# Two-layer decoder trunk with routed experts: the job loop turned by half a step, its gate and up weights loaded in two halves

## The chip, the cores and the metric

One Trainium2 chip, one core. The metric is the device time of one execution in microseconds (us). The profile is one profiled execution on the same chip; times of single instructions and waits come from it.

## What is computed

Two layers, each an attention and recurrence part followed by a mixture of experts. The change touches the experts alone. For 256 tokens x (1024 wide), each token is given two of 32 experts, with weights; every expert is a gated two-matrix product of inner width 256, in float32:

```python
combine = (jax.nn.one_hot(expert_id, N_EXPERTS, dtype=f32) * e_w[..., None]).sum(1).astype(dt)
h = jax.nn.silu(jnp.einsum('nd,edf->nef', xt, w_gate)) * jnp.einsum('nd,edf->nef', xt, w_up)
y = jnp.einsum('nef,ne,efd->nd', h, combine, w_down)
```

## The kernel before

Tokens are sorted by expert into `xs` (1024 x 512 slots and padding). An expert works on a window of 64 slots: the first 31 experts (0 to 30) are written out one after the other ("static" experts, `step(e)`); the last expert, and each further window of an expert that has more than 64 tokens, is a **job**. How many jobs there are depends on the data, so they run in a loop with a count read from memory (`jobs_i`, made on VectorE by `make_jobs`), on each engine its own `Fori` loop. `jobs_i` holds first the window starts of the jobs, then their experts, then the count and the number of jobs of the layers before.

For one expert or job: ScalarE copies the window (`xw`, L1545, in the job loop L1586). TensorE makes gate and up over 8 chunks of the model width (`gate_up`, L1169; 32 matmuls in the profile, 16 for a half). ScalarE applies silu (L1536), VectorE multiplies (`gate_times_up`, L2180), TensorE turns h (`turn_h`, L1174), ScalarE copies it back (`copy_hT`, L1539), TensorE makes the down product (L1179), ScalarE copies the result (`copy_y`, L1548), TensorE turns it (`turn_result`, L1185), and VectorE stores it into `ysT` (`store`, L2183). After the last job the results are turned back (L1283) and combined (L1293), and VectorE adds them to x (L2231).

In `step(e)` the static experts overlap: between the two halves of gate and up of expert e stand turn_h of e-1 and the turned result of e-2, and behind them the down of e-1. The job loop has no such overlap: a job runs from its window to its stored result, then the next begins. At the head of the job loop stand eight matmuls on a constant (`spin(0, 0, 4)`, L768). Ahead of the loop TensorE turns the result of expert 30 (`finish_y(NEX - 1)`, with NEX = 31) and waits until it is stored.

The weights of an expert are three loads of 1024 KB (gate, up, down), issued by SP in program order on one queue. Static experts have five places, three of them slots of `ring`. All jobs use slot 2 (`JOB_SLOT`): SP issues a job's gate and up when the gate and up of the job before are done (`job["gu_done"]`), and its down when the down of the job before is done. The first job's loads are issued when expert 27, the last in slot 2, is done.

A `Signal` is a semaphore with a count per layer and a credit that is given at the start; the signals in `job` are counted on over both layers (`before` is the number of jobs of earlier layers, `lay` the layer, `g = before + it`).

## Time and profile before

| | |
|---|---|
| median of 3 runs | 916.18 us (913.98 to 918.61) |
| profiled execution | 915.86 us, its span 913.8 us |
| TensorE (PE) busy | 842.7 us, 92% of the span |
| VectorE (DVE), ScalarE (ACT) busy | 293.8 us, 265.5 us |
| layer 0: start of the job loop's gate and up | 422.81 us from the span's start |
| layer 1: start of the job loop's gate and up | 858.88, 870.29 and 881.54 us |

How to read the rows: times are us from the span's start, then a duration in us. PE is TensorE's matmuls, PEld its weight loads (they overlap), SPq is SP issuing a transfer, L12 is a line of the kernel. In square brackets is how long the engine had been idle before, and what ended it. The chain of waits follows back from the last instruction what released each piece; "issue" in it is time in which the engine waited for nothing that the profile shows.

### The profile page before, as it was taken

What the parts mean: (1) busy time and instruction counts of PE and PEld (TensorE: products, weight loads), DVE (VectorE), ACT (ScalarE), POOL (GpSimd) and SP (SyncE); (2) the same over time, 40 slices, a digit from 0 to 9 for tenths busy, and PEclk for the clock granted to TensorE, in tenths of its full rate; (3) what the DMA queues carried; (4) which work ended last, traced back from release to release, by engine and by line L of the source; (5) the groups of instructions that cost most, each with busy time, mean ns of one, the idle gap of its engine ahead of it and who ended that gap; (6) DMA issues with size and microseconds to landing.
All of it is one profiled execution on the core that took longest, in us unless ns stands there. A gap on an engine that the chain in (4) does not pass through costs nothing. (4 is left out here: it accounts for less than half of the span.)

```text
span 913.8 us, 14726 instructions
## 1 busy us (share of the span) xinstructions
PE 842.7 (92%) x4990; PEld 491.7 (54%) x4990; DVE 293.8 (32%) x843; ACT 265.5 (29%) x710; POOL 74.0 (8%) x79
## 2 busy tenths in 40 slices
PE   7999999999999988887999999999999998888877
PEld 6654876555545444444574577656554554434434
DVE  2238784441321111111213778444232111111102
ACT  3134472322222322221303437221232322222111
POOL 1180000040000000000009000004000000000000
PEclk9999999999999999999999999999999999999999
DMA  8992302738999999994629321264799999999451
GB/s 278 290 276 94 138 4 92 281 134 320 422 420 420 421 420 421 421 421 183 199 95 296 109 94 46 93 236 179 281 423 420 420 422 420 420 420 422 192 210 46
DMA packets 65769, 248.94 MB, mean 272 GB/s; under 512 B 22553, under 2 KB 26361, under 8 KB 40356
## 3 DMA queue, kind: packets, MB, share of 16 engines
q1 hardware_dynamic: 64700, 244.81, 68.6%
q0 software_dynamic: 432, 1.59, 0.8%
q10 hardware_dynamic: 568, 1.65, 0.5%
q8 instruction: 41, 0.67, 0.3%
q14 instruction: 28, 0.23, 0.1%
HBM read 246.97 MB, written 2.63 MB: 273 GB/s over the span
## 5 line engine op out<-in xcount | busy, mean ns | idle before, releaser
L1169 PE MATMUL PS<-ring,arena 128*64 128x256 f32 x1344 | 168.6, 393 | 20.4 <-DMA ring<-in_moe_w_up 18.9
L1169 PEld LDWEIGHTS PS<-ring,arena 128*64 128x64 f32 x1344 | 89.5, 135 | 99.6 <-DMA ring<-in_moe_w_up 34.4
L2183 DVE COPY arena<-PS 128x512 f32 x66 | 45.7, 692 | 268.4 <-PE PS L1185 268.4
L794 PE MATMUL PS<-ring,arena 128*128 128x512 f32 (+2 forms) x320 | 112.3, 508 | 0.0
L794 PEld LDWEIGHTS PS<-ring,arena 128*128 128x128 f32 x320 | 56.0, 189 | 50.1 <-issue 42.8
L1179 PE MATMUL PS<-ring,arena 128*64 128x512 f32 x336 | 79.4, 593 | 1.8 <-ACT arena L1539 1.8
L1536 ACT ACTIVATE arena<-PS 128x128 f32<-128x128 f32 x66 | 18.3, 277 | 156.5 <-PE PS L1169 156.5
L2180 DVE TENSOR_TENSOR arena<-arena,PS 128x128 f32<-128x128 f32 x66 | 19.0, 288 | 127.1 <-ACT arena L1536 127.1
L1169 PE MATMUL PS<-arena 128*64 128x256 f32 x384 | 49.4, 397 | 10.1 <-DMA arena<-in_moe_w_up 6.8
L1539 ACT ACTIVATE arena<-PS 128x128 f32<-128x128 f32 x66 | 18.3, 277 | 129.3 <-PE PS L1174 129.3
L1169 PE MATMUL PS<-keep,arena 128*64 128x256 f32 x384 | 48.5, 393 | 4.2 <-DMA keep<-in_moe_w_up 4.2
L1548 ACT ACTIVATE arena<-PS 128x512 f32<-128x512 f32 x66 | 39.4, 597 | 39.0 <-PE PS L1179 38.9
L1545 ACT ACTIVATE arena<-arena 128x512 f32 x60 | 38.0, 634 | 30.0 <-issue 28.2
L1179 PE MATMUL PS<-arena 128*64 128x512 f32 x192 | 45.1, 591 | 0.0
L1169 PEld LDWEIGHTS PS<-arena 128*64 128x64 f32 x384 | 27.1, 135 | 32.7 <-issue 21.2
L1185 PE MATMUL PS<-cst,arena 128*128 128x128 f32 x264 | 40.0, 274 | 5.0 <-ACT arena L1548 5.0
L1179 PEld LDWEIGHTS PS<-ring,arena 128*64 128x64 f32 x336 | 23.4, 135 | 33.3 <-issue 26.9
L1169 PEld LDWEIGHTS PS<-keep,arena 128*64 128x64 f32 x384 | 25.5, 134 | 25.8 <-DMA keep<-in_moe_w_up 7.7
L1313 ACT ACTIVATE arena<-PS 128x512 f32<-128x512 f32 (+5 forms) x50 | 25.6, 526 | 45.1 <-PE PS L1075 27.4
L1185 PEld LDWEIGHTS PS<-cst,arena 128*128 128x128 f32 x264 | 30.5, 140 | 10.7 <-ACT arena L1548 10.7
L1036 PE MATMUL PS<-ring,arena 128*128 128x512 f32 x80 | 36.2, 599 | 0.0
L721 POOL TENSOR_SCALAR arena<-arena,cols 128x256 f32<-128x256 f32 x32 | 31.0, 969 | 52.1 <-DVE arena L1679 48.9
(325 smaller groups left out, 1008.7 us busy)
## 6 DMA issues: line engine op xcount, KB each, us to landing
ring<-in_moe_w_gate SPq DMA_DIRECT2D x42, 1024.0 KB, 17.6
ring<-in_moe_w_up SPq DMA_DIRECT2D x42, 1024.0 KB, 19.7
ring<-in_moe_w_down SPq DMA_DIRECT2D x42, 1024.0 KB, 16.1
arena<-in_moe_w_down SPq DMA_DIRECT2D x24, 1024.0 KB, 17.8
ring<-in_w_in SPq DMA_DIRECT2D x6, 2048.0 KB, 9.8
keep<-in_moe_w_gate SPq DMA_DIRECT2D x12, 1024.0 KB, 17.2
keep<-in_moe_w_up SPq DMA_DIRECT2D x12, 1024.0 KB, 19.6
arena<-in_moe_w_gate SPq DMA_DIRECT2D x12, 1024.0 KB, 20.2
```

Of the source, the lines that this page charges most:

```text
L721: link(pool.tensor_scalar((both if j == 0 else tap)[:, k, :], conv_in[:, 2 * i + k, j:j + SEQ], w, None, ALU.mult))
L794: ins = pe.matmul(bank(use)[:, at0:at0 + b - a], xT[:, m, c * P:(c + 1) * P], w[:, m, a - o:b - o], start=(m == 0), stop=(m == KM - 1))
L1036: m = pe.matmul(bank(use), yT_b[i][:, c * P:(c + 1) * P], w_out_view(half)[:, 3 + i, :], start=(i == 0), stop=(i == 4))
L1169: ins = pe.matmul(PS[k * WIN:(k + 1) * WIN, u % 3, 0:FE], xw[u % 3][:, m, :], w[:, :, m, k:FE:2], start=(m == 0), stop=(m == KM - 1))
L1179: ins = pe.matmul(PS[k * WIN:(k + 1) * WIN, 4 + u % 3, :], hT[:, f, :], w[:, f, k * 512:(k + 1) * 512], start=(f == 0), stop=(f == 1))
L1185: ins = pe.transpose(PS[:, 7, j * P:(j + 1) * P], yw[u % 3][:, j * P:(j + 1) * P], ident)
L1313: ins = act.activation(dst, src, ACT.Copy, **kw)
L1536: return act.activation(sg, PS[:, u % 3, 0:P], ACT.Silu)
L1545: act.activation(xw[u % 3], xs[:, :, bass.ds(o, WIN)], ACT.Copy).then_inc(xw_ready.sem, 1)
L1548: return act.activation(yw[u % 3], PS[:, 4 + u % 3, :], ACT.Copy)
L2180: return dve.tensor_tensor(h, sg, PS[:, u % 3, P:2 * P], ALU.mult)
L2183: return dve.tensor_copy(ysT[:, :, bass.ds(o, WIN)].rearrange("p (k j) n -> p k j n", k=2), PS[:, 7, :].rearrange("p (j k n) -> p k j n", ...
```

## The change

The job loop is turned by half a step on all engines. An iteration starts with gate and up of its job, and only then the result of the item in front of it (the last static expert in the first iteration, the job before in the others) is turned on TensorE, between gate and up and turn_h. The result of the last job is turned and stored behind the loop. For that the result of expert 30 goes out of the static part (`finish_y(NEX - 1)`, `y_copy(NEX - 1, ...)` and `stored(NEX - 1)`), `y_copied`, `yT_full` and `y_stored` of the static experts count to NEX - 1, the jobs' own signals take over from there with one more per layer (`g + lay`), the jobs' results use the buffer and bank of expert 30 (`JOB_Y`), and `jobs_i` has one entry more, the window of expert 30, ahead of the jobs' windows. The spin at the loop's head and the waits ahead of the loop are gone. The gate and up weights of a job are loaded in two halves of the model width (rows 0 to 3 and 4 to 7 of the 8 chunks), each half with a transfer of 512 KB for gate and one for up; a half is issued when the same half of the job before is done, and TensorE waits for each half by itself.

```diff
                 with sp.Fori(0, n_jobs) as it:
-                    q = lay * NE + job_entry(sp, 1, it, NE - 1)
-                    wait_job(sp, "gu_done", before + it)
-                    load_gate_up(q, w_gu(JOB_SLOT), job["gu_landed"].sem)
+                    q = lay * NE + job_expert(sp, it)
+                    for half, (left, landing) in enumerate((("gu1_done", "gu1_landed"), ("gu_done", "gu2_landed"))):
+                        rows_of = slice(half * (KM // 2), (half + 1) * (KM // 2))
+                        wait_job(sp, left, before + it)
+                        for k, name in enumerate(("moe_w_gate", "moe_w_up")):
+                            sp.dma_start(w_gu(JOB_SLOT)[:, k, rows_of],
+                                         t[name].rearrange("l e (p m) f -> (l e) p m f", m=KM)[q][:, rows_of])\
+                                .then_inc(job[landing].sem, 16)
                     wait_job(sp, "y_full", before + it)
                     load_down(q, w_dn(JOB_SLOT), job["dn_landed"].sem)
...
                 finish_down(NEX - 1)
-                finish_y(NEX - 1)
-
-                pe.wait_ge(y_copied.sem, y_copied.at(lay, NEX))
-                pe.wait_ge(y_stored.sem, y_stored.at(lay, NEX))
-                pe.wait_ge(hT_ready.sem, hT_ready.at(lay, NEX))
-                settle(pe)
+
                 with pe.Fori(0, n_jobs) as it:
                     g = before + it
-                    spin(0, 0, 4)
                     wait_job(pe, "xw_ready", g + 1)
-                    wait_job(pe, "gu_landed", g + 1, 32)
-                    gate_up(JOB, w_gu(JOB_SLOT), range(KM)).then_inc(job["gu_done"].sem, 1)
+                    wait_job(pe, "gu1_landed", g + 1, 32)
+                    gate_up(JOB, w_gu(JOB_SLOT), range(KM // 2)).then_inc(job["gu1_done"].sem, 1)
+                    wait_job(pe, "gu2_landed", g + 1, 32)
+                    gate_up(JOB, w_gu(JOB_SLOT), range(KM // 2, KM)).then_inc(job["gu_done"].sem, 1)
+                    wait_job(pe, "y_copied", g + lay + 1)
+                    pe.wait_ge(y_stored.sem, y_stored.at(lay, NEX - 1))
+                    wait_job(pe, "y_stored", g + lay)
+                    turn_result(JOB_Y).then_inc(job["yT_full"].sem, 1)
                     wait_job(pe, "h_ready", g + 1)
+                    pe.wait_ge(hT_ready.sem, hT_ready.at(lay, NEX))
                     turn_h().then_inc(job["hT_full"].sem, 1)
                     wait_job(pe, "hT_ready", g + 1)
                     wait_job(pe, "dn_landed", g + 1, 16)
-                    down(JOB, w_dn(JOB_SLOT)).then_inc(job["y_full"].sem, 1)
-                    wait_job(pe, "y_copied", g + 1)
-                    wait_job(pe, "y_stored", g)
-                    turn_result(JOB).then_inc(job["yT_full"].sem, 1)
-
-
-                pe.wait_ge(y_stored.sem, y_stored.at(lay, NEX))
-                wait_job(pe, "y_stored", before + n_jobs)
+                    down(JOB_Y, w_dn(JOB_SLOT)).then_inc(job["y_full"].sem, 1)
+
+                done = before + n_jobs + lay
+                wait_job(pe, "y_copied", done + 1)
+                wait_job(pe, "y_stored", done)
+                turn_result(JOB_Y).then_inc(job["yT_full"].sem, 1)
+
+                wait_job(pe, "y_stored", done + 1)
                 pe.sem_inc(slot_left.sem, 1)
...
-                y_copy(NEX - 1, NEX - 1)
-
-                act.wait_ge(h_ready.sem, h_ready.at(lay, NEX))
-                act.wait_ge(y_full.sem, y_full.at(lay, NEX))
                 settle(act)
                 with act.Fori(0, n_jobs) as it:
                     g = before + it
-                    o = job_entry(act, 0, it, NSLOT)
+                    o = job_window(act, it)
                     wait_job(act, "gu_done", g)
                     act.activation(xw[JOB], xs[:, :, bass.ds(o, WIN)], ACT.Copy).then_inc(job["xw_ready"].sem, 1)
+                    act.wait_ge(y_full.sem, y_full.at(lay, NEX))
+                    act.wait_ge(yT_full.sem, yT_full.at(lay, NEX - 3))
+                    wait_job(act, "y_full", g)
+                    wait_job(act, "yT_full", g + lay)
+                    copy_y(JOB_Y).then_inc(job["y_copied"].sem, 1)
                     wait_job(act, "gu_done", g + 1)
+                    act.wait_ge(h_ready.sem, h_ready.at(lay, NEX))
                     wait_job(act, "h_ready", g)
                     silu(JOB).then_inc(job["sg_ready"].sem, 1)
                     wait_job(act, "hT_full", g + 1)
-                    wait_job(act, "y_full", g)
                     copy_hT().then_inc(job["hT_ready"].sem, 1)
-                    wait_job(act, "y_full", g + 1)
-                    wait_job(act, "yT_full", g)
-                    copy_y(JOB).then_inc(job["y_copied"].sem, 1)
+
+                wait_job(act, "y_full", before + n_jobs)
+                wait_job(act, "yT_full", before + n_jobs + lay)
+                copy_y(JOB_Y).then_inc(job["y_copied"].sem, 1)
...
-                    o = job_entry(dve, 0, it, NSLOT)
+                    o = window_in_front(dve, it)
                     wait_job(dve, "sg_ready", g + 1)
                     gate_times_up(JOB).then_inc(job["h_ready"].sem, 1)
-                    wait_job(dve, "yT_full", g + 1)
-                    wait_job(dve, "y_stored", g)
+                    wait_job(dve, "yT_full", g + lay + 1)
+                    wait_job(dve, "y_stored", g + lay)
                     store(o).then_inc(job["y_stored"].sem, 1)
+
+                o = window_in_front(dve, n_jobs)
+                wait_job(dve, "yT_full", before + n_jobs + lay + 1)
+                wait_job(dve, "y_stored", before + n_jobs + lay)
+                store(o).then_inc(job["y_stored"].sem, 1)
```

In the kernel after, lines have moved by 8 to 22: gate_up is L1182 there, turn_h L1187, down L1192, turn_result L1198. TensorE, from the entry of the job loop on, before (L1260 is the loop, L526 the jobs' waits, L768 the spin):

```order
L1260 UNCONDITIONAL_BRANCH [waits hT_ready,y_copied,y_stored]
L768 MATMUL PS<-cst 128x256 x4
L526 ISA
L526 REGISTER_ALU [waits job_xw_ready]
L1169 MATMUL PS<-ring,arena 64x256 [waits job_gu_landed]
L1169 MATMUL PS<-ring,arena 64x256 x15
L526 REGISTER_ALU
L1174 MATMUL PS<-cst,arena 128x128 [waits job_h_ready]
L526 REGISTER_ALU [waits job_hT_ready]
L1179 MATMUL PS<-ring,arena 64x512 [waits job_dn_landed]
L1179 MATMUL PS<-ring,arena 64x512 x3
L1185 MATMUL PS<-cst,arena 128x128 [waits job_y_stored,job_y_copied]
```

TensorE at the same place, after (L1268 is the loop, L534 the jobs' waits):

```order
L1268 UNCONDITIONAL_BRANCH
L1268 ISA
L534 REGISTER_ALU [waits job_xw_ready]
L1182 MATMUL PS<-ring,arena 64x256 [waits job_gu1_landed]
L1182 MATMUL PS<-ring,arena 64x256 x7
L1182 MATMUL PS<-ring,arena 64x256 [waits job_gu2_landed]
L1182 MATMUL PS<-ring,arena 64x256 x7
L534 ISA
L534 REGISTER_ALU [waits y_stored,job_y_copied]
L1198 MATMUL PS<-cst,arena 128x128 [waits job_y_stored]
L1198 MATMUL PS<-cst,arena 128x128 x3
L534 REGISTER_ALU
L1187 MATMUL PS<-cst,arena 128x128 [waits hT_ready,job_h_ready]
```

The spin and the three waits at the branch are gone, gate and up have a wait ahead of each half, and the turned result (L1185, now L1198) has moved from behind down to between gate and up and turn_h. (A matmul of this list is two in the profile.)

SP in the job loop, before (L600 gate and up, L603 down):

```order
L526 ISA
L600 ISA [waits job_gu_done]
L600 DMA ring<-in_moe_w_gate 128x2048
L600 DMA ring<-in_moe_w_up 128x2048
L603 DMA ring<-in_moe_w_down 128x2048 [waits job_y_full]
```

SP in the job loop, after (L679 gate and up, L611 down):

```order
L534 ISA
L679 ISA [waits job_gu1_done]
L679 DMA ring<-in_moe_w_gate 128x1024
L679 DMA ring<-in_moe_w_up 128x1024
L679 ISA [waits job_gu_done]
L679 DMA ring<-in_moe_w_gate 128x1024
L679 DMA ring<-in_moe_w_up 128x1024
L611 DMA ring<-in_moe_w_down 128x2048 [waits job_y_full]
```

Two loads have become four of half the size, the first two of them behind a wait for the first half only.

ScalarE in the job loop, before (L1586 the window, L1536 silu, L1539 hT, L1548 the result):

```order
L1586 ISA [waits job_gu_done]
L1586 ACTIVATE arena<-arena 128x512
L526 REGISTER_ALU
L1536 ACTIVATE arena<-PS 128x128 [waits job_h_ready,job_gu_done]
L1539 ACTIVATE arena<-PS 128x128 [waits job_y_full,job_hT_full]
L1548 ACTIVATE arena<-PS 128x512 [waits job_yT_full,job_y_full]
```

ScalarE at the same place, after (L1596 the window, L1562 the result, L1550 silu, L1553 hT):

```order
L1596 ISA [waits job_gu_done]
L1596 ACTIVATE arena<-arena 128x512
L1598 REGISTER_ALU [waits y_full]
L534 ISA [waits job_y_full,yT_full]
L1562 ACTIVATE arena<-PS 128x512 [waits job_yT_full]
L534 REGISTER_ALU
L1550 ACTIVATE arena<-PS 128x128 [waits job_h_ready,h_ready,job_gu_done]
L1553 ACTIVATE arena<-PS 128x128 [waits job_hT_full]
```

The copy of the result has moved from the loop's end to between the window and silu, where it is the result of the item in front.

## Rows read from the trace of the kernel before

**Rows 1.** The chain of waits, layer 1: start us, us, what

```profile
696.11 1.58 issue
...
742.45 26.23 DMA ring<-in_moe_w_up
...
854.51 0.61 ACT arena L1548
855.16 0.66 PE PS L1185 x4
855.82 1.17 issue
...
863.38 6.87 DMA ring<-in_moe_w_up
870.29 3.87 PE PS L1169 x32
...
881.54 3.87 PE PS L1169 x32
```

**Rows 2.** The timeline of all engines, layer 0, around the job loop's entry

```profile
403.24 0.38 SPq L600 DMA_DIRECT2D ring<-in_moe_w_up  x1
...
415.71 0.27 ACT L1539 ACTIVATE arena<-PS 128x128 f32<-128x128 f32 x1
...
416.45 1.94 PE L1179 MATMUL PS<-ring,arena 128*64 128x512 f32 x8
...
422.81 3.86 PE L1169 MATMUL PS<-ring,arena 128*64 128x256 f32 x32
```

**Rows 3.** The timeline of all engines, layer 1, job loop

```profile
839.25 0.38 SPq L600 DMA_DIRECT2D ring<-in_moe_w_up  x1
...
851.78 0.27 ACT L1539 ACTIVATE arena<-PS 128x128 f32<-128x128 f32 x1
...
852.53 1.94 PE L1179 MATMUL PS<-ring,arena 128*64 128x512 f32 x8
...
855.49 0.64 ACT L1586 ACTIVATE arena<-arena 128x512 f32 x1 [0.38 <-issue]
...
858.88 3.84 PE L1169 MATMUL PS<-ring,arena 128*64 128x256 f32 x32
...
862.94 0.34 SPq L600 DMA_DIRECT2D ring<-in_moe_w_gate  x1
...
863.42 0.33 PE L1174 MATMUL PS<-cst,arena 128*128 128x128 f32 x1 [0.69 <-DVE arena L2180]
...
864.20 1.94 PE L1179 MATMUL PS<-ring,arena 128*64 128x512 f32 x8 [0.45 <-ACT arena L1539]
...
866.83 0.66 PE L1185 MATMUL PS<-cst,arena 128*128 128x128 f32 x4 [0.69 <-ACT arena L1548]
...
867.45 1.97 PE L768 MATMUL PS<-cst 128*128 128x256 f32 x8
```

**Rows 4.** Landings: the up load issued at 839.25, then the one at 403.24

```profile
ring<-in_moe_w_up SPq DMA_DIRECT2D x1, 1024.0 KB, 13.0
...
ring<-in_moe_w_up SPq DMA_DIRECT2D x1, 1024.0 KB, 12.9
```

**Rows 5.** Landings: the gate load issued at 862.94, the up load at 863.38

```profile
ring<-in_moe_w_gate SPq DMA_DIRECT2D x1, 1024.0 KB, 4.8
...
ring<-in_moe_w_up SPq DMA_DIRECT2D x1, 1024.0 KB, 6.9
```

**Rows 6.** Windows: stretch, its length, busy of each engine, PEclk, DMA share, GB/s

```profile
422.00:423.00 1.00, 1.00 (x7) 0.62 (x7) 0.00 (x0) 0.00 (x0) 0.00 (x0) 1.00 1.05 412
619.00:620.00 1.00, 1.00 (x3) 0.78 (x3) 0.88 (x6) 0.00 (x0) 0.00 (x0) 0.50 0.94 393
854.00:858.00 4.00, 2.13 (x13) 1.36 (x10) 0.69 (x1) 1.24 (x2) 0.00 (x0) 1.00 0.01 2
```

**Rows 7.** SP's waits, 440 to 700 us: us in total, times, longest

```profile
SPq L600 <- PE PS L794: 25.0, 1, 25.0
```

More of the change, by code:

```diff
@@ L92 @@
 JOB = NEX % 3
+JOB_Y = (NEX - 1) % 3
 C128 = [("ident", 128), ("before", 128), ("causal", 256), ("after", 256), ("iota", 512),
@@ L344, in trunk @@
         jt = carve(NJOB, NE)
-        jobs = carve(2 * NJOB + 2)
+        jobs = carve(2 * NJOB + 3)
         extra_gu = carve(2, KM, FE)
@@ L355, in trunk @@
         offs_i = sb("offs_i", [1, NE], I32)
-        jobs_i = sb("jobs_i", [1, 2 * NJOB + 2], I32)
+        jobs_i = sb("jobs_i", [1, 2 * NJOB + 3], I32)
         jobs_before = sb("jobs_before", [1, 1])
@@ L455, in trunk @@
         y_full = Signal("y_full", NEX, credit=2)
-        y_copied = Signal("y_copied", NEX, credit=3)
-        yT_full = Signal("yT_full", NEX, credit=3)
-        y_stored = Signal("y_stored", NEX, credit=1)
+        y_copied = Signal("y_copied", NEX - 1, credit=3)
+        yT_full = Signal("yT_full", NEX - 1, credit=3)
+        y_stored = Signal("y_stored", NEX - 1, credit=1)
         jobs_made = Signal("jobs_made", 1)
@@ L462, in trunk @@
         job = {n: Signal(f"job_{n}", 0, credit=c) for n, c in
-               (("gu_landed", 0), ("dn_landed", 0), ("xw_ready", 0), ("gu_done", 1), ("sg_ready", 0), ("h_ready", 1),
-                ("hT_full", 0), ("hT_ready", 0), ("y_full", 1), ("y_copied", 0), ("yT_full", 0), ("y_stored", 1))}
-        credited = [*evacuated, x_new, gu_done, h_ready, hT_ready, y_full, y_copied, yT_full, y_stored, slot_left, job["gu_done"], job["h_ready"],
-                    job["y_full"], job["y_stored"]]
+               (("gu1_landed", 0), ("gu2_landed", 0), ("dn_landed", 0), ("xw_ready", 0), ("gu1_done", 1), ("gu_done", 1),
+                ("sg_ready", 0), ("h_ready", 1), ("hT_full", 0), ("hT_ready", 0), ("y_full", 1), ("y_copied", 1),
+                ("yT_full", 1), ("y_stored", 1))}
+        credited = [*evacuated, x_new, gu_done, h_ready, hT_ready, y_full, y_copied, yT_full, y_stored, slot_left, job["gu1_done"], job["gu_done"],
+                    job["h_ready"], job["y_full"], job["y_copied"], job["yT_full"], job["y_stored"]]
         def is_filled(lay, use):
@@ L516, in job_counts, with job_window, window_in_front, job_expert @@
         def job_counts(eng):
-            return (eng.value_load(jobs_i[0:1, 2 * NJOB:2 * NJOB + 1], min_val=1, max_val=NJOB),
-                    eng.value_load(jobs_i[0:1, 2 * NJOB + 1:2 * NJOB + 2], min_val=0, max_val=NJOB * DEPTH))
-        def job_entry(eng, column, it, most):
-            return eng.value_load(jobs_i[0:1, bass.ds(it + column * NJOB, 1)], min_val=0, max_val=most)
+            return (eng.value_load(jobs_i[0:1, 2 * NJOB + 1:2 * NJOB + 2], min_val=1, max_val=NJOB),
+                    eng.value_load(jobs_i[0:1, 2 * NJOB + 2:2 * NJOB + 3], min_val=0, max_val=NJOB * DEPTH))
+        def job_window(eng, it):
+            return eng.value_load(jobs_i[0:1, bass.ds(it + 1, 1)], min_val=0, max_val=NSLOT)
+        def window_in_front(eng, it):
+            return eng.value_load(jobs_i[0:1, bass.ds(it, 1)], min_val=0, max_val=NSLOT)
+        def job_expert(eng, it):
+            return eng.value_load(jobs_i[0:1, bass.ds(it + NJOB + 1, 1)], min_val=0, max_val=NE - 1)
         def wait_job(eng, name, g, unit=1):
@@ L2200, in _ @@
                 gated(1, 1)
-                for e in range(NEX):
+                for e in range(NEX - 1):
                     stored(e)
@@ L2209, in _ @@
                         n_jobs, before = job_counts(dve)
[L2211 removed]
+                dve.wait_ge(y_stored.sem, y_stored.at(lay, NEX - 1))
                 settle(dve)
```

16 lines of the change are left out of this document (8 added, 8 removed).

## Prediction

> **What bounds the kernel now.** I read the chain of waits first, because only what lies on it can shorten the run. In both layers the 31 static experts run against their weight stream: late in layer 1 the chain is one weight transfer of 26.23 us after another [rows 1]. That stretch is not touched by the change. Behind it stand the places that are. From the last static expert to the first job the chain goes copy of the result (0.61), its turning (0.66), 1.17 in which TensorE waits for nothing but the store of that result and the loop's entry, then eight spin matmuls, all before gate and up can start [rows 1]. From job to job it is one transfer of 6.87 between two gate-and-up pieces that start at 870.29 and 881.54 [rows 1]: the next job's weights go into the same slot, so their load is issued only after the last gate-and-up matmul. Then I read the timeline of both job loops for the steps in between [rows 2, 3], then the landings [rows 4, 5]. Gate and up run on TensorE once in layer 0's loop (422.81) and three times in layer 1's (858.88, 870.29, 881.54) [rows 1 to 3], so there are four jobs, two entries, and two transitions from job to job.
>
> **Entry, both layers.** TensorE is done with the last static down at 854.47 (852.53 + 1.94) and starts gate and up at 858.88: 4.41 us. In layer 0 it is 418.39 to 422.81: 4.42 us [rows 2, 3]. After the change neither the result's copy, turning and store nor the spin stands there. What else could be late?
> The window copy of ScalarE: it was behind the result's copy; now it follows the last hT copy, which ends at 852.05, and with the 0.38 of loop entry and the 0.64 of the copy itself [rows 3] it is done at 853.07, before 854.47. In layer 0, 415.98 + 1.02 = 417.0, before 418.39 [rows 2].
> The first job's weights: the up load issued at 839.25 lands 13.0 later, at 852.25; in layer 0 403.24 + 12.9 = 416.14 [rows 2 to 4]. Both are 2.2 us early, and SP has two more issues there at 0.44 each (862.94 to 863.38 is the spacing of two [rows 1, 3]), which lie behind a backlog of 13 us.
> The loop entry of TensorE itself: nothing shows it without waits. Where a job's turning ends and the loop jumps back, the spin starts at 867.45, before the turning's modelled end at 867.49 [rows 3], so a branch behind queued matmuls costs 0. ScalarE's exposed entry costs 0.38 [rows 3]. A piece of 1.58 us in which TensorE stood with no visible wait is on the chain at 696.11 [rows 1]; that is the far end. I take 0.1, near the branch on TensorE, since eight down matmuls are queued ahead of it. Gain: 4.41 + 4.42 - 0.2 = **8.6 us** (5.7 to 8.8).
> What comes early in layer 0 shifts all of layer 1: the first expert load there (SP's L600) stands 25.0 us behind a TensorE product of that layer (L794) [rows 7], so the weight stream of layer 1 starts earlier by the same amount.
>
> **From job to job, layer 1 only.** Take T as the start of a job's gate and up. Before: T to T is 11.41 and 11.25, together 22.66 [rows 1, 3].
> TensorE's own work after the change: gate and up 3.84 (858.88 to 862.72), 0.70 until turn_h (863.42), until down 0.78 (864.20), down 1.94 (866.14) [rows 3]: 7.26. The turned result (0.66 [rows 3]) is put into the 0.70 in which TensorE waits for silu and product; its cover is exactly that wait and it costs 0 to 0.1 per job. If the cover were gone it would cost 0.66. On ScalarE the result's copy now waits for the previous down, and behind it stand silu and the hT copy; that down is over when gate and up begin, so the copy (0.61) lies beside them. On VectorE the store comes behind the gate product and only the next turning, a job later, waits for it. The spin of jobs two and three (1.97 at 867.45 [rows 3]) ended before the weights came: taking it out gives nothing by itself.
> The weights: half one is free when half of gate and up is done (1.94 of 3.87), the issue follows a product's end by 0.22 (862.72 to 862.94), so at T + 2.16. On an empty queue the first 1024 KB landed 4.8 after its issue and the whole 2048 KB 7.3 (863.38 + 6.9 - 862.94) [rows 1, 3, 5]. Half one is 1024 KB in two transfers: T + 7.0, at most 0.44 more for its second issue, against 7.26 needed. Half two follows in the same queue: T + 2.16 + 7.3 = T + 9.5, against 7.26 + 1.94 = 9.2 needed: a wait of 0.3. In the second transition the previous down load (1024 KB) stands ahead in the queue. By the rate of 412 GB/s, taken from the stretch with w_in's shorter pieces of 2 KB per row [rows 6] (the halves have 4 KB, the whole 8 KB), a job's 3072 KB take 7.6, so the second transition is limited by the stream about as much as by TensorE: 0.3 more at most. I take 0.5 for both: 2 x 7.26 + 0.5 = 15.0, gain 22.66 - 15.0 = **7.6 us**. Best end: no wait, 14.5, gain 8.1. Worst end: half two's second transfer, issued at T + 4.5, needs the 6.9 of an up load that shares with another: T + 11.4, a wait of 2.2 each time, gain 3.7.
> Two whole loads landed after 7.3 where the first alone took 4.8, so what a transfer costs besides its bytes is not paid twice in a row [rows 1, 3, 5]. A rule of the Trainium skill speaks against the split all the same: DMA: Bandwidth & Descriptors (section Rules for kernel authors) wants 1 MiB or more per transfer and small ones merged, and its section Anatomy of one DMA puts a fixed 2.0 us on each transfer besides bytes at 436 GB/s. By that, as an estimate, four halves one after the other are 4 x (2.0 + 1.2) = 12.8 us where two whole loads are 8.8, and the transitions would gain nothing. By it the trace's two loads should have taken 8.8, and they took 7.3; rival (c) prices it from rows.
>
> **Tail.** After the last down, copy, turning and store stay where they were; the loop's exit on each engine falls under down's 1.94. I take 0.1 in all for turned results that don't fit their cover (0 to 0.4).
>
> **Sum.** 8.6 + 7.6 - 0.1 = 16.1. The profiled execution took 915.86, so 899.8; the median of the runs is 0.3 higher, so **900.1 us**.
>
> **Rivals.**
> (a) The weights stay the bound in the transitions: half two lands late by the 2.2 above. For it: the queue also carries down, and two more issues stand in SP's order. Against it: the queue is idle until half one is issued, as its slot frees 1.96 earlier. Gain 3.7 in place of 7.6: **904**.
> (b) The entry is not free: the 1.58 piece without a visible wait [rows 1] appears at both entries, which spin and store have hidden. Gain less by 3: **903**.
> (c) Each half pays what a transfer costs besides its bytes, one after the other. From the rows that is 4.8 - 2.5 = 2.3 (1024 KB at 412 GB/s are 2.5), so four pieces of 512 KB take 4 x (2.3 + 1.3) = 14.4, half two lands at T + 16.6, and a transition is 16.6 - 1.94 = 14.6 against 11.3: the transitions lose 2 x 14.6 - 22.66 = 6.5, and the entries' 8.6 go back: **914**. Against it stands the 7.3 for two loads, which this would put at 9.6. It is the Trainium skill's rule above.
> (d) The split does not do what it says: SP issues in order, and if half one's issue waits behind something, the transitions stay as they are. Against it: SP has nothing left between the down issue of one job and the next job's gate-and-up. Only the entries gain: **907.6**.
> (e) Slower: without the spins the clock of TensorE falls to its lower level in the job loops. It did at 619 to 620, where 0.50 (1.2 of 2.4 GHz) was granted [rows 6], after the small router products. Price: a job is 3.84 + 0.66 + 0.33 + 1.94 = 6.8 us of TensorE, doubled over four jobs +27: **927**. It decides the sign once some 16 us of TensorE work run at the lower level. Against it: at 854 to 858 TensorE was busy 2.13 of 4.00 and had 1.00 [rows 6], and the new loop leaves it about 0.5 idle in 7.5. The Trainium skill has this mechanism as a rule: TensorE: Matmul & The Clock Gate (section HAM oscillation) tells of a kernel in which each wait for a DMA throttled the clock again. Here TensorE waited for each job's weights and the clock stayed, so the trace so far goes against it.
>
> **How the numbers follow.** The forecast, 898 to 902, has 0.69; (a) 0.12; (b) 0.07; (c), (d) and (e) 0.03 each; 0.03 stays for what I don't see. The low-clock stretch before the expert work of layer 1 may also fall a little differently on matmuls, about 1 us either way, and the runs of before lie from 913.98 to 918.61. So the range goes from 897 to 904.5: it holds the forecast, (a) and (b), and leaves out the others. A change of 0.5% (4.6 us) is about what a measurement of this kernel can tell from none. Faster by more than that: forecast, (a), (b), (d) and most of the rest, 0.93. Within: (c) and a little, 0.04. Slower: (e), 0.03.
>
> **What would show it.** In the changed kernel's trace: gate and up of the first job start within 0.4 of the last static down's end in both layers, with no piece of spin there. Between the starts of gate and up of two jobs in layer 1, about 7.5. The turning of the result stands between gate-and-up and turn_h with no more than 0.1 of added idle time. TensorE waits, if at all, between the two halves of gate and up, on the up load, for 0.2 to 0.4. The granted clock stays at 1.00. A wait of 1 us or more before the first half would say that half one is late; one of 2 before the second half is (a); 1.2 or more before the first job is (b).

## The result, and the profile after

The changed kernel took 915.52 us (median of 20 runs, 907.55 to 922.79), the kernel before 921.85 (20 runs, 913.98 to 929.48) beside it. The ratio is 0.9928 [0.9908, 0.9948]: 6.6 us faster (4.8 to 8.5), where 16.1 were predicted. The three runs of before that stood ahead of the prediction (median 916.18) were at the low end of what it does: 5.7 of the 15.4 us between the forecast of 900.1 and the 915.52 are that, and from here on ratios count. The profiled execution of after is its longest run, a slow one (span 920.8, mean granted clock 0.970), so only its steps in the job loops are used, which add up to the same in e5, e8 and e11 below, and not its span.

**The entries.** The timeline of after, layer 0 (start us, us, engine, line; in brackets the idle time before and what ended it):

```profile
422.85 0.64 ACT L1596 ACTIVATE arena<-arena 128x512 f32 x1 [0.36 <-issue]
...
422.96 1.94 PE L1192 MATMUL PS<-ring,arena 128*64 128x512 f32 x8
...
424.73 3.79 PE L1182 MATMUL PS<-ring,arena 128*64 128x256 f32 x32
```

The last static down ends at 424.90 and gate and up stand right at it; their modelled start even lies 0.17 ahead. ScalarE's window copy was done at 423.49. In before 4.42 lay between [rows 2]. From the last static down's start to the turning back of the results behind the loop, layer 0 takes 11.58 (422.96 to 434.54), where before took 15.98 (416.45 to 432.43): 4.40 gained.

**Layer 1.** The same timeline of after, layer 1:

```profile
866.16 1.94 PE L1192 MATMUL PS<-ring,arena 128*64 128x512 f32 x8
...
867.93 3.80 PE L1182 MATMUL PS<-ring,arena 128*64 128x256 f32 x32
...
870.12 0.34 SPq L679 DMA_DIRECT2D ring<-in_moe_w_gate  x1
870.56 0.37 SPq L679 DMA_DIRECT2D ring<-in_moe_w_up  x1
871.65 0.65 PE L1198 MATMUL PS<-cst,arena 128*128 128x128 f32 x4
...
871.91 0.33 SPq L679 DMA_DIRECT2D ring<-in_moe_w_gate  x1
...
872.34 0.38 SPq L679 DMA_DIRECT2D ring<-in_moe_w_up  x1
872.42 0.33 PE L1187 MATMUL PS<-cst,arena 128*128 128x128 f32 x1
...
876.24 2.04 PE L1182 MATMUL PS<-ring,arena 128*64 128x256 f32 x16 [1.11 <-DMA ring<-in_moe_w_up]
...
879.29 2.04 PE L1182 MATMUL PS<-ring,arena 128*64 128x256 f32 x16 [1.00 <-DMA ring<-in_moe_w_up]
...
885.44 2.03 PE L1182 MATMUL PS<-ring,arena 128*64 128x256 f32 x16 [0.70 <-DMA ring<-in_moe_w_up]
...
887.99 2.03 PE L1182 MATMUL PS<-ring,arena 128*64 128x256 f32 x16 [0.51 <-DMA ring<-in_moe_w_up]
...
891.92 1.94 PE L1192 MATMUL PS<-ring,arena 128*64 128x512 f32 x8 [0.87 <-DMA ring<-in_moe_w_down]
...
896.46 2.83 PE L1297 MATMUL PS<-cst,arena 128*128 128x128 f32 x15 [1.09 <-DVE arena L2200]
```

These rows answer to [rows 3]. The entry is as in layer 0: down's start to gate and up is 1.77 where it was 6.35, a gain of 4.58. The jobs start at 867.93, 876.24 and 885.44, so the two transitions take 8.31 and 9.20, 17.51 where they took 22.66: 5.15 gained. But TensorE waits for weights at every half of the second and third job, 3.32 in all, and 0.87 for the last down's, so from the last job's start to the turning back it takes 11.02 (885.44 to 896.46) in place of 9.59 (881.54 to 891.13): 1.43 lost. Layer 1 together: 30.30 for 38.60, 8.30 gained; both loops 12.70.

The chain of waits of after answers to [rows 1] (start us, us, what):

```profile
866.23 1.87 PE PS L1192 x8
868.10 3.65 PE PS L1182 x32
...
872.34 6.91 DMA ring<-in_moe_w_up
...
884.78 7.10 DMA ring<-in_moe_w_down
...
896.46 5.35 PE PS L1297 x32
```

The piece of 1.17 without a visible wait, the copy and the spin are gone from the entry, which is down and then gate and up. Transfers are still on the chain behind it: half two's up load, issued at 872.34, lands 6.91 later, and the last job's down load, issued when the down before it is done, 7.10 later.

**What gave the rest back** is not in the job loops. It is the start of layer 1, where VectorE makes the first product of the layer and TensorE waits for it. Timeline of before, then its window from 452 to 460 (stretch, its length, busy of each engine, granted clock, DMA share, GB/s):

```profile
451.87 1.29 DVE L1659 TENSOR_TENSOR arena<-PS,g 128x512 f32<-128x512 f32 x2 [1.30 <-issue]
...
453.39 7.17 PE L807 MATMUL PS<-arena,ring 128*128 128x256 f32 x32 [1.48 <-DVE arena L1659]
```

```profile
452.00:460.00 8.00, 6.61 (x31) 5.84 (x32) 1.64 (x4) 2.17 (x7) 0.87 (x4) 1.00 0.22 84
```

and of after, the same two groups (L1675 and L820 there) and the same window:

```profile
458.00 1.29 DVE L1675 TENSOR_TENSOR arena<-PS,g 128x512 f32<-128x512 f32 x2 [5.31 <-issue]
...
459.51 9.18 PE L820 MATMUL PS<-arena,ring 128*128 128x256 f32 x32 [5.50 <-DVE arena L1675]
```

```profile
452.00:460.00 8.00, 2.45 (x17) 2.10 (x16) 2.36 (x5) 3.82 (x12) 0.87 (x4) 0.80 0.48 185
```

VectorE is back at the head of its layer loop and waits for nothing that the profile shows for 5.31 us, 1.30 before. TensorE waits 4.02 longer (5.50 for 1.48), and then its 32 matmuls take 9.18 for 7.17, as the granted clock has fallen meanwhile (0.80 in the window, before 1.00). Together 6.0. So 12.7 less 6.0 leaves 6.7, and 6.6 were measured.

### The profile page after: what moved, and what is told of

The parts are those of the page before. It is cut to its first block and busy times, and to the rows that moved or that the text cites. A ratio compares the mean times of both kernels' runs of the same rounds, so it can differ in the third digit from the quotient of the medians.

```text
span 920.8 us, 14819 instructions
## 1 busy us (share of the span) xinstructions
PE 853.7 (93%) x4958; PEld 501.8 (54%) x4958; DVE 294.0 (32%) x843; ACT 266.4 (29%) x710; POOL 74.4 (8%) x79
## 5 line engine op out<-in xcount | busy, mean ns | idle before, releaser
L1182 PE MATMUL PS<-ring,arena 128*64 128x256 f32 x1344 | 170.5, 395 | 20.8 <-DMA ring<-in_moe_w_up 19.3
L1182 PEld LDWEIGHTS PS<-ring,arena 128*64 128x64 f32 x1344 | 91.3, 136 | 101.2 <-DMA ring<-in_moe_w_up 35.1
L1192 PE MATMUL PS<-ring,arena 128*64 128x512 f32 x336 | 79.6, 593 | 2.2 <-ACT arena L1553 1.3
L1550 ACT ACTIVATE arena<-PS 128x128 f32<-128x128 f32 x66 | 18.3, 278 | 146.3 <-PE PS L1182 146.3
L1182 PE MATMUL PS<-arena 128*64 128x256 f32 x384 | 50.5, 403 | 9.2 <-DMA arena<-in_moe_w_up 5.5
L1553 ACT ACTIVATE arena<-PS 128x128 f32<-128x128 f32 x66 | 18.3, 277 | 124.5 <-PE PS L1187 124.5
L1182 PE MATMUL PS<-keep,arena 128*64 128x256 f32 x384 | 48.5, 393 | 4.2 <-DMA keep<-in_moe_w_up 4.2
L1562 ACT ACTIVATE arena<-PS 128x512 f32<-128x512 f32 x66 | 39.4, 598 | 40.7 <-PE PS L1192 40.4
L1192 PE MATMUL PS<-arena 128*64 128x512 f32 x192 | 45.1, 591 | 0.0
L1182 PEld LDWEIGHTS PS<-arena 128*64 128x64 f32 x384 | 26.9, 136 | 32.5 <-issue 19.5
L1198 PE MATMUL PS<-cst,arena 128*128 128x128 f32 x264 | 40.3, 276 | 2.8 <-ACT arena L1562 2.8
L1192 PEld LDWEIGHTS PS<-ring,arena 128*64 128x64 f32 x336 | 24.1, 135 | 33.1 <-issue 25.9
L1182 PEld LDWEIGHTS PS<-keep,arena 128*64 128x64 f32 x384 | 25.5, 134 | 25.8 <-DMA keep<-in_moe_w_up 7.7
L820 PE MATMUL PS<-arena,ring 128*128 128x256 f32 x128 | 30.5, 399 | 6.8 <-DVE arena L1675 6.8
```

The costliest lines, as they stand in the source:

```text
L820: ins = pe.matmul(bank(use)[:, k * SEQ:(k + 1) * SEQ], w_in_view(0)[:, m, (2 * i + k) * P:(2 * i + k + 1) * P], xT[:, m, :], start=(m == 0 ...
L1182: ins = pe.matmul(PS[k * WIN:(k + 1) * WIN, u % 3, 0:FE], xw[u % 3][:, m, :], w[:, :, m, k:FE:2], start=(m == 0), stop=(m == KM - 1))
L1192: ins = pe.matmul(PS[k * WIN:(k + 1) * WIN, 4 + u % 3, :], hT[:, f, :], w[:, f, k * 512:(k + 1) * 512], start=(f == 0), stop=(f == 1))
L1198: ins = pe.transpose(PS[:, 7, j * P:(j + 1) * P], yw[u % 3][:, j * P:(j + 1) * P], ident)
L1562: return act.activation(yw[u % 3], PS[:, 4 + u % 3, :], ACT.Copy)
```

## The experiments

Names below: e1 and so on by their order. All were timed beside the kernel before over 6 to 12 runs, but for e10, e14 and e15, which have one run each. For each kernel the table has what the trace says of the two job loops (from the start of the last static down to that of the turning back, both layers, as worked out above; before 54.58) and of the start of layer 1, and the ratio of the device times.

| kernel | loops, us | against before | idle of VectorE, layer 1's start | ratio to before |
|---|---|---|---|---|
| after | 11.58 + 30.30 | -12.7 | 5.31 | 0.9928 [0.9908, 0.9948] |
| e1 after, with the spin | 13.67 + 32.30 | -8.6 | 5.34 | 0.9968 [0.9937, 0.9998] |
| e2 before, without it | 14.17 + 38.36 | -2.1 | 1.30 | 0.9993 [0.9962, 1.0024] |
| e3 turned, whole loads | 11.57 + 37.25 | -5.8 | 5.13 | 1.0019 [0.9989, 1.0050] |
| e4 not turned, halves | 15.97 + 36.61 | -2.0 | 1.30 | 0.9989 [0.9959, 1.0019] |
| e5 after, 48 increments | 11.56 + 30.31 | -12.7 | 1.28 | 0.9874 [0.9838, 0.9910] |
| e8 e5 and short spins | 11.56 + 30.22 | -12.8 | 1.28 | 0.9888 [0.9832, 0.9943] |
| e11 e5, 5 and 3 chunks | 11.57 + 30.30 | -12.7 | 1.28 | 0.9882 [0.9848, 0.9916] |
| e12 e5, with the spin | 13.66 + 31.94 | -9.0 | 1.28 | 0.9953 [0.9922, 0.9984] |
| e13 before, 30 in the layer | 15.98 + 38.79 | +0.2 | 5.34 | 1.0066 [1.0037, 1.0095] |

Loops and, where VectorE idles over 5, 6.0 more give the measured ratio within its interval everywhere in the table but in e12 (1 per cent of 921 is 9.2 us).

### One part of the change at a time

**e1**: after, with the spin put back at the loop's head.

```diff
                     g = before + it
+                    spin(0, 0, 4)
                     wait_job(pe, "xw_ready", g + 1)
```

> The changed kernel with the eight spin matmuls put back at the head of the job loop. Clock theory: the job loops became 12.7 us shorter in the trace, as the two loops' stretches show (15.98 to 11.58 and 38.60 to 30.30 us), and the rest of the forecast is lost because TensorE, without the spins, is granted its lower level more often (mean clock 0.970 to 0.989 in the changed kernel's runs, 0.993 in the one profile of before). Then the clock of these runs goes up by 0.003 or more on average and the time is within 2 us of the changed kernel's or better, although the spins cost up to 2 x 1.97 us at the two entries. Weights theory: only the late second half and the late down load took the rest; then the spins cost their 4 us at the entries, the clock stays as it is, and the time is about 4 us over the changed kernel's, that is 0.996 to 0.998 of before.

Measured 917.00, ratio 0.9968, against 0.9928 for after: some 3.7 us of the gain lost. The traces' loops give 4.1, so the spin costs about what it takes at the two entries. The mean granted clock of its runs was 0.984, that of after 0.981: if the spin lifted the clock, that gave less than the spin cost.

**e2**: before, with nothing but the spin taken out.

```diff
                     g = before + it
-                    spin(0, 0, 4)
                     wait_job(pe, "xw_ready", g + 1)
```

> The kernel before without the spin at the head of the job loop, nothing else changed. Clock theory: the entries give 2 x 1.97 = 3.9 us, and lower grants of the clock take about as much back, so 0.998 to 1.003 of before, with a mean clock lower by 0.003 or more than that of before. Weights theory: 3.9 us faster, 0.9955, at the same clock.

Measured 921.47, 0.9993: 0.6 faster (2.2 slower to 3.5 faster). The spin did stand on the path at the entries: in layer 0 the loop is 1.81 shorter. But layer 1 gains 0.24 only. The timeline of e2, its second and third job:

```profile
874.70 3.86 PE L1169 MATMUL PS<-ring,arena 128*64 128x256 f32 x32 [2.71 <-DMA ring<-in_moe_w_up]
...
885.92 5.46 PE L1169 MATMUL PS<-ring,arena 128*64 128x256 f32 x32 [2.60 <-DMA ring<-in_moe_w_up]
```

The third job's gate and up take 5.46, and the windows of e2 say why (stretch, its length, busy of each engine, granted clock, DMA share, GB/s):

```profile
874.70:878.60 3.90, 3.86 (x32) 2.12 (x32) 0.00 (x0) 0.00 (x0) 0.00 (x0) 1.00 0.44 185
885.92:891.40 5.48, 5.46 (x32) 2.86 (x32) 0.00 (x0) 0.00 (x0) 0.00 (x0) 0.69 0.33 139
```

Behind the wait of 2.71 the second job's gate and up still ran at 1.00; behind the wait of 2.60 the third's were at the lower level (1.2 GHz) for part of the time. In before the spin runs in these waits. So rival (e)'s mechanism exists in this loop, one step of 1.6 us large; in the turned loop with halves, whose waits are up to 1.11 in after and 2.22 in e11, it did not show. The mean clock over the runs of e2 was 0.982, of before 0.987, as the theory of the clock in its expectation had it.

**e3**: the loop turned as in after, with the whole loads of before.

```diff
-                    for half, (left, landing) in enumerate((("gu1_done", "gu1_landed"), ("gu_done", "gu2_landed"))):
...
+                    wait_job(sp, "gu_done", before + it)
+                    load_gate_up(q, w_gu(JOB_SLOT), job["gu1_landed"].sem)
```

> The turned loop without the halves: a job's gate and up weights in two whole loads, issued when its predecessor's whole gate and up is done. Both theories: the entries keep their 8.8 us; from job to job the weights are needed at T + 7.3 and land at T + 3.84 + 0.22 + 7.3 = T + 11.4, so the starts of gate and up in layer 1 lie 11.4 apart as before. Weights theory: 0.9905 of before at its clock. Clock theory: TensorE waits 4 us for weights at each transition, so the clock is lower than in the changed kernel and the time is 0.995 or more.

**e4**: the loop and the spin of before, with the loads in halves and a wait ahead of each half of gate and up, as in after.

```diff
-                    wait_job(sp, "gu_done", before + it)
-                    load_gate_up(q, w_gu(JOB_SLOT), job["gu_landed"].sem)
+                    for half, (left, landing) in enumerate((("gu1_done", "gu1_landed"), ("gu_done", "gu2_landed"))):
...
```

> The kernel before with the weights of gate and up in two halves, the loop not turned, the spin in place. From job to job TensorE's own way is 3.84 + 3.42 until down ends, 0.70 copy of the result, 0.66 turning and 1.97 spin: 10.6 us, and both halves have landed by T + 9.5. So 10.6 in place of 11.4 and 11.25: 1.5 us in all, 0.9985 of before, by either theory; a period under 10 or over 11.4 would speak against the reading of the landings.

e3 took 921.50, 1.0019, with the stall at the start of layer 1 in it; e4 918.68, 0.9989. In e3 the jobs start at 859.80, 871.10 and 883.84. The timeline of e3, second and third job:

```profile
871.10 5.39 PE L1177 MATMUL PS<-ring,arena 128*64 128x256 f32 x32 [4.09 <-DMA ring<-in_moe_w_up]
...
883.84 5.45 PE L1177 MATMUL PS<-ring,arena 128*64 128x256 f32 x32 [3.93 <-DMA ring<-in_moe_w_up]
```

Turned alone, TensorE does its work and then waits 4 us for the whole load, and after each such wait gate and up run 1.6 longer at a clock of 0.69 (the window 871.10 to 876.50). The transitions, 11.30 and 12.74, are then longer than before's. In e4 the jobs start at 861.15, 871.49 and 881.80, 10.34 and 10.31 apart: halved alone, the weights come ahead of the spin's end and TensorE, with spin, turned result and its waits, becomes the bound. So in the transitions the turn alone loses 1.4 us and the halves alone gain 2.0; together they gain 5.15.

### The stall at the start of layer 1

From the head of the layer to its jump back VectorE's trace has 784 instructions in before and 814 in after (layer 0, with its one job). The profile's q14, one of its two queues for instructions, moved 30 blocks in after:

```profile
q14 instruction: 30, 0.25, 0.1%
```

That is 0.25 MB in 30 packets, some 8 KB each (28 and 0.23 in before). The number of blocks alone is no sign of the stall: e10 and e15 below also moved 30 and don't have it. The Trainium skill, Runtime: NRT & Kernel Launch (section Instruction fetch mechanics), says that a taken branch whose target lies outside the engine's window of code has to fetch it first, an instruction-fetch stall. The trace agrees so far that VectorE stands at this jump: from its branch to its next instruction it records 4.65 in after (452.90 to 457.55) and 0.63 in before (450.79 to 451.42). That it fetches code there is not shown, and before jumps back nearly as far, so the jump alone isn't it. The theory to test was that it hangs on where the layer's instructions lie in the blocks. Increments of a semaphore of VectorE's own shift them, in e5 to e7, e9 and e10 ahead of the layers:

```diff
+            for _ in range(48):
+                settle(dve)
             dve.wait_ge(angles_dma, 32)
```

> The changed kernel with 48 semaphore increments more in VectorE's program, ahead of the layer loop, where VectorE waits 5.7 us for its first load anyway. Code theory: at the start of layer 1 the changed kernel's VectorE stood 5.31 us for nothing visible ahead of its first product, 1.30 before; its program is 30 instructions longer and the queue that loads instructions moved 30 blocks in place of 28. The end of the layer's code lies just over the edge of an 8192-byte block, so the jump back finds its target not loaded. Then shifting the code by 48 instructions takes the stall away: idle ahead of that product 1.3, no low clock at 452 to 459, 4 us of wait and 2 of slow matmuls less, 909 us or 0.987 of before. Rival (the turned loop's order itself delays VectorE there, for instance by a wait whose signal comes late): nothing changes, 915 us or 0.993, idle 5.3.

> The kernel before with 32 such increments at the same place, so that its layer code ends where the changed kernel's ends. Code theory: the stall of 5.3 us appears at the start of layer 1 in a kernel whose loops are untouched, with 30 instruction blocks loaded and a low clock behind it, 5 to 6 us, 1.006 of before. Rival: no change, 1.000.

> The changed kernel with 128 increments, which is 8192 bytes, one whole block. Code theory: the layer's code ends at the same place within a block as in the changed kernel, so the stall of 5.3 is still there and the time is the changed kernel's, 0.993 of before. Rival (VectorE needed some extra instructions ahead of the loop, or more code is better for another reason): as with 48.

e5, 48 of them in after: 910.02, 0.9874, the stall is gone. Timeline of e5:

```profile
449.16 1.29 DVE L1677 TENSOR_TENSOR arena<-PS,g 128x512 f32<-128x512 f32 x2 [1.28 <-issue]
...
450.68 7.17 PE L820 MATMUL PS<-arena,ring 128*128 128x256 f32 x32 [1.47 <-DVE arena L1677]
```

e7, 128 of them in after, by its expectation one whole block: the stall is back, VectorE idle 5.57 and TensorE waiting 5.75. Its time, 924.57 (1.0041 [1.0009, 1.0073]), is also that of the 128 increments: VectorE's first cast is at 13.10 in place of 6.56, and the last static down of layer 0 starts at 427.78, in e5, e8, e11 and e12 at 417.66 to 420.07. e6, 32 of them in before, was to give it the stall and did not (1.28; 920.95, 1.0004 [0.9962, 1.0046]).

So two more places were tried, 22 and 26:

> The kernel before with 22 increments of VectorE's own semaphore ahead of the layers; nothing is left out, the job loops are untouched. Theory that the stall at the start of layer 1 hangs on where VectorE's instructions lie in their 8192-byte blocks: this puts the end of the layer's body where the changed kernel has it, so the idle time before layer 1's first product goes from 1.30 to 5.1 to 5.3 and TensorE's first product there waits 5.5 in place of 1.48; time +5 to +6 us, ratio 1.006. Theory that the turned loop itself delays VectorE there: idle stays at 1.30, ratio 1.000.

> The same with 26 increments, for one look at the trace: the position is known only to a few instructions (32 gave 1.28). Code theory: 5.1 to 5.3 idle before layer 1's first product with 22 or with 26 or with both. Turned-loop theory: 1.30 with both.

Neither had it: 1.29 and 1.27 (e9 921.76, 1.0018 [0.9992, 1.0045]; e10 919.9 in its one run). That left the turned loop itself as a suspect, or the fact that such a shift moves both ends of the layer, while the change makes the layer longer: it begins behind the same number of VectorE's instructions in both kernels, and its jump back comes 30 later in after. In e13 to e15 the increments stand inside the layer, so that with 30 it begins and ends where after's does:

```diff
+                for _ in range(30):
+                    settle(dve)
                 dve.wait_ge(y_stored.sem, y_stored.at(lay, NEX))
```

> The kernel before with 30 increments of VectorE's own semaphore inside each layer, ahead of its job loop; nothing is left out. The changed kernel's layer is 30 instructions of VectorE longer than before's, and begins at the same instruction; this gives the untouched job loops a layer of the same beginning and the same length. Theory that the stall at the start of layer 1 hangs on where both ends of the layer lie in VectorE's 8192-byte blocks (22, 26 and 32 increments ahead of the layers moved both ends together and gave 1.3): idle before layer 1's first product 5.1 to 5.3, TensorE's first product 5.5 later there, time +5 to +6 us over before. Theory that the turned loop itself is the cause: 1.3, and time within 2 us of before.

> The same with 24 increments inside each layer, for one look. If the layer's length decides at its edge of a block, 24 and 30 tell on which side: 5.1 to 5.3 with both would put the edge at less than 24 instructions past before's end, 1.3 with 24 alone between 24 and 30. Turned-loop theory: 1.3.

> The same with 36 increments inside each layer, for one look. Block theory: 5.1 to 5.3 as with 30 (the end stays past the edge for a whole block), unless the edge must lie among the last few instructions, then 1.3. Turned-loop theory: 1.3.

e13 has it, with the job loops of before. Timeline of e13:

```profile
460.35 1.29 DVE L1659 TENSOR_TENSOR arena<-PS,g 128x512 f32<-128x512 f32 x2 [5.34 <-issue]
...
461.87 8.87 PE L807 MATMUL PS<-arena,ring 128*128 128x256 f32 x32 [5.53 <-DVE arena L1659]
```

927.49, 1.0066: 6.1 us slower, where stall and low clock are 4.05 + 1.70. e14 (24) and e15 (36) have 1.28 and 1.29 in their one run each (928.72 and 917.92, from which nothing is read). Over all kernels the jump itself, from VectorE's branch to its next instruction, takes 4.47 to 4.90 in the five with the stall and 0.60 to 0.63 in the twelve without. So the stall comes from where the layer ends among VectorE's code, not from the turned loop; the place is narrower than six instructions to either side of after's. What VectorE waits for there, the runs don't show.

### The transitions, and the clock

**e8**: e5 with two matmuls on a constant behind each job's down and four behind the loop.

```diff
                     down(JOB_Y, w_dn(JOB_SLOT)).then_inc(job["y_full"].sem, 1)
+                    spin(0, 0, 1)
...
                 turn_result(JOB_Y).then_inc(job["yT_full"].sem, 1)
+                spin(0, 0, 2)
```

> The 48 increments, and spin matmuls where TensorE waits anyway: two behind each job's down (in the profile's count, 0.49 us, against waits of 0.65 to 1.1 for weights or the result's copy) and four behind the loop while the last result is stored (0.98 against 1.09). Clock theory: part of what the spins' removal cost comes back, the mean clock is 0.002 or more above that of the kernel with 48 increments alone, and the time 1 to 2 us lower, 0.985 of before. Rival (spins only cost): 0.3 us slower than with the increments alone, the clock equal.

**e12**: e5 with the spin of before at the loop's head (the diff of e1).

> The changed kernel with 48 increments and the eight matmuls on a constant at the head of the job loop. They stand on the path at both entries (2 x 1.97 = 3.9) and beside waits of 0.5 to 1.0 in the transitions, where they add about 1 each: by the traces' path alone +5 over the version without them (910.0), so 915. Theory that without them the granted clock is lower (0.983 in place of 0.987) and that this costs 3: mean clock 0.987 and 912. Without the clock's part: clock 0.983 and 915.

Both ask whether work put into TensorE's waits lifts the clock. e8: 909.85, 0.9888, no other time than e5's; mean granted clock of its runs 0.981, e5's 0.983. e12: 916.70, 0.9953, mean clock 0.981. Neither filler nor spin lifts it, which speaks against the theory that after's clock (0.981 over its runs, before 0.987) is lower for want of the spin. But e1 beside after and e2 beside before point the other way, so the theory is neither shown nor refuted. In the profiles of after, e5 and e7 the turning back behind layer 1's loop took 5.28 to 5.35 in place of 3.68 at a lower clock, in e8, e11 and e12 it did not; in e12 that behind layer 0's loop did, 5.31 with the spin in the loop. These 1.6 to 1.7 stand in no sum here. Where the lower mean comes from stays open. By the loops e12 should be 9.0 faster than before, and 4.3 (1.5 to 7.2) were measured; that is open too.

**e11**: e5 with the halves cut 5 to 3 in place of 4 to 4.

```diff
-                        rows_of = slice(half * (KM // 2), (half + 1) * (KM // 2))
+                        rows_of = (slice(0, 5), slice(5, KM))[half]
...
-                    gate_up(JOB, w_gu(JOB_SLOT), range(KM // 2)).then_inc(job["gu1_done"].sem, 1)
+                    gate_up(JOB, w_gu(JOB_SLOT), range(5)).then_inc(job["gu1_done"].sem, 1)
```

> The changed kernel with 48 increments and the job's gate and up in 5 and 3 chunks in place of 4 and 4. Theory that a transition lasts as long as one half takes from its matmuls over its new load to the next matmuls: with 4 and 4 half two's cycle was 9.10 and 9.45 (857.87, 866.97, 876.42), half one's 7.75 and 8.97. With 5 and 3, half two has 1.45 + 0.23 + 7.06 less 0.6 for its smaller bytes = 8.1, half one 2.42 + 0.23 + 5.56 + 0.6 = 8.8: the starts of half two 8.8 or less apart, and from the first job's start to the turning back in layer 1 27.5 in place of 28.54. Theory that the queue's rate sets it (3072 KB for a job, however cut): 28.5. Time by the first 0.5 to 1 less than with 4 and 4 (910.0), by the second the same; the trace decides.

909.11, 0.9882, and from the first job's start to the turning back 28.54 (856.76 to 885.30), to 0.01 what e5 has (855.92 to 884.46). The wait has moved whole to the first piece. Timeline of e11:

```profile
865.93 3.86 PE L1182 MATMUL PS<-ring,arena 128*64 128x256 f32 x32 [1.96 <-DMA ring<-in_moe_w_up]
...
875.42 3.87 PE L1182 MATMUL PS<-ring,arena 128*64 128x256 f32 x32 [2.22 <-DMA ring<-in_moe_w_up]
```

From job to job it is 9.17 and 9.49. However the load is cut, the sum stays, as the theory of the queue's rate had it. Windows of before (whole loads), with DMA share and GB/s in the last two columns:

```profile
865.00:872.00 7.00, 5.43 (x34) 3.14 (x32) 0.69 (x1) 1.23 (x2) 0.00 (x0) 1.00 0.99 419
```

and of e5 (halves):

```profile
860.00:867.00 7.00, 4.65 (x30) 1.76 (x28) 0.98 (x2) 1.55 (x4) 0.00 (x0) 1.00 1.02 330
867.00:876.00 9.00, 6.88 (x45) 3.10 (x45) 0.98 (x2) 1.79 (x4) 0.00 (x0) 1.00 0.98 340
```

The 16 DMA engines are as busy in e5 as in before, all the time from one job to the next, but move a fifth less. A job's 3072 KB (3.15 MB) at 335 GB/s take 9.4 us, and in e5 the second halves start 9.10 and 9.45 apart. In after the windows of 4 us from 872 to 888 have 303, 339, 355 and 390. The turn of the loop isn't the reason, as e4 moved 337 and 370 (865 to 871 and 875 to 881). Nor do the halves' shorter pieces alone slow it. Window of after, in which the first job's halves land behind the static experts' loads, and 269 of 380 packets are the halves' 4 KB pieces:

```profile
860.00:864.00 4.00, 4.00 (x31) 2.10 (x29) 0.98 (x2) 0.56 (x2) 0.00 (x0) 1.00 1.02 411
```

What slows them when four short loads and a down follow each other in the loop was not tried.

## Why the prediction was wrong, step by step

**Entry: right.** Predicted 4.41 + 4.42 less 0.2, 8.6 in both layers. Measured 4.58 at layer 1's entry and 4.40 over all of layer 0 (its entry 4.59, from 6.36 to 1.77, and 0.19 lost behind its one job): 9.0. Gate and up start at the last down's modelled end, ScalarE's copy was ready 1.4 ahead in layer 0, and the loop's entry on TensorE cost nothing; rival (b) did not happen.

**The transitions and the tail: the wrong end taken.** Predicted 7.6 less 0.1, measured 5.15 less 1.43, that is 3.7. TensorE's own work was right: where it waits for no weights, from turned result to down, it does what was listed, the turned result (871.65) costing nothing against turn_h (872.42). SP's first issue came at T + 2.19 (870.12), as put (2.16). The step that failed is "half two follows in the same queue: T + 9.5": the 7.3 of two whole loads was counted from half one's issue, as if half two's bytes had been in the queue from then on. Half two's second issue is at T + 4.41 and landed 6.91 later, at T + 11.32, and the queue moved 303 and 339 GB/s meanwhile (872 to 876 and 876 to 880), not 412. Half one was late too. Landing of the up load issued at 870.56, in after:

```profile
ring<-in_moe_w_up SPq DMA_DIRECT2D x1, 512.0 KB, 5.6
```

That is about T + 8.2, where the working had T + 7.0; the wait of 1.11 ahead of the second job is the sign that it had named for this. For half two the working had its landing as the worst end, T + 11.4 and a gain of 3.7, and it was named as rival (a), with a chance of 0.12. In size (a) is what happened; that the gain agrees to 0.1 is partly luck, since of the 4.2 of waits 0.87 are for a load that (a) does not have: the last job's down load is issued only when the down before it is done, in a full queue. The 412 came from a stretch with a backlog in the queue [rows 6]. The first job's halves, behind a backlog, moved 411, and before's whole loads 419 in the loop; halves in the loop did not.

**The rule against the split**, with its 12.8 for four halves in a row, did not decide: the four took 9.13 from the first issue (870.12) to the last landing (879.25), though half two's first issue came 1.79 behind half one's. The fixed 2.0 us in it are, in the Trainium skill, DMA: Bandwidth & Descriptors (section Anatomy of one DMA), a fit to transfers that GpSimd issues; here SP issues them. Rival (c) had half two landing at T + 16.6; it was T + 11.3. That halves are dearer than whole loads is right all the same: it shows as a lower rate, and not as a fixed 2.0 us paid four times.

**The clock: the forecast held in the loops.** From 867.93 to 896.46 the granted clock of after was 1.00; the first job's gate and up took 3.80, each half of the others 2.03 or 2.04. Rival (e) was priced for this loop and did not happen in it. e2 and e3 show that it was no idle fear: without the spin, gate and up took 5.4 to 5.5 behind three of their four waits of 2.6 to 4.1 us.

**What was not in it: 6.0 us at the start of layer 1.** The prediction costed VectorE's part of the change by its products and stores only. Thirty instructions more in its layer, none of them long, moved the loop's jump to a place where VectorE's next instruction comes 4.65 behind it in place of 0.63, with TensorE waiting and its clock falling. e13 shows that this, and not the order of the work, was the cause. In numbers: 16.1 less 3.8 (transitions and tail), plus 0.4 (entries), less 6.0 is 6.7.

e5, the changed kernel with 48 increments, is 11.6 us (8.3 to 14.9) faster than before: that is what the new order of work gives without the stall. e8 and e11 are the same within their intervals.

## What to carry to other kernels

A transition is costed from the issue of each transfer, not from the first of them, and with the rate of the stretch in question: the rate read where the queue had a backlog was a best end here. A change that adds or removes instructions in a loop of several blocks of code should be looked at where each engine jumps back, since a stall there needs no waiting instruction; here padding by 48 increments told it, while 128 would not have. And two parts of a change that alone make the transitions 1.4 us longer (turned) and 2.0 shorter (halved) can make them 5 shorter together, so neither part's own run prices the sum.

## What was not expected of the hardware

VectorE's jump back over a layer of some 800 instructions took 0.60 to 0.63 us in twelve of the kernels here (VectorE idle 1.27 to 1.30 around it) and 4.47 to 4.90 in five (5.13 to 5.57), by the place of the code: with 30 instructions more in before's layer VectorE idled 5.34, with 24 1.28, with 36 1.29, in one profiled execution each; 48 ahead of the layers took the stall from after, 128 gave it back. The 16 DMA engines at a busy share of about 1.0 moved 419 GB/s in before's job loop, 330 and 340 in e5's halved one, and 303 to 390 in after's.
